# Scan weights and weight rows prepared by the host, and a new order of scalar copies, q/k norm and PSUM banks in a two-layer attention, scan and expert kernel

## The diff under test

The host lays out every weight so that a partition's part of a load is one contiguous row. It also spreads B and C over their block positions, with zeros between. The factor (lam_bar - 1)/lam is multiplied into C instead of B, by GpSimd in both layers (`ssm_outputs`); B comes as it is loaded. TensorE's transposes of B and C, VectorE's scaling and masking, and ScalarE's copies of B go. In layer 0 ScalarE scales all of `hT`. The query and key/value products use the bank pairs 6 and 4 in turn, and the transposes three banks. ScalarE does `gelu_square(0)` behind `q_out(1)` and `bu_out(7)` behind `gate(5)`; VectorE does `qk_norm` ahead of `tile(10)`; TensorE does `scores(0)` and `gate(5)` ahead of `outputs(2, 0)`. The start's transfers change order: rows of u between the two halves of the turned x, b and c behind x.

```diff
-                    for u, w in enumerate((w_gate, w_up)):
+                    for u in range(2):
                         if 0 < n < UNITS_A:
                             sp.wait_ge(free_a[2 * k - 2 + u], (l + 1) * A_FIRST)
-                        sp.dma_start(gate_up_unit(k)[:, :, u, :], w[lq, :, :, c:c + D]).then_inc(gate_up_loaded[k], 16)
+                        part = slice(u * A_SIZE, (u + 1) * A_SIZE)
+                        sp.dma_start(gate_up_rows(k)[:, part], w_gate_up[lq, c, :, part]).then_inc(gate_up_loaded[k], 16)
...
+            def ssm_outputs(l):
+
+                pool.wait_ge(c_loaded, upto(l, c_loaded, 16))
+                f_re, f_im, less_re, less_im = (bc(ssm_par[:, l, i, :], 2, 2 * GRP) for i in (1, 2, 3, 4))
+                c_re, c_im = craw[:, 0, :, :], craw[:, 1, :, :]
+                for i, (c, f) in enumerate(((c_re, f_re), (c_im, f_im), (c_re, less_im), (c_im, less_re))):
+                    pool.tensor_tensor(cprod[:, i, :, :], c, f, ALU.mult).then_inc(pool_chain, done.add())
+                pool.wait_ge(pool_chain, done.n)
+                if l:
+                    pool.wait_ge(down_free[3], l * B_USES[3])
+                planes = [cT[:, i, :, :].rearrange("p m (q s) -> p (m q) s", s=2 * GRP) for i in range(3)]
+                for dst, first, second, op in ((0, 0, 1, ALU.subtract), (1, 1, 0, ALU.subtract), (2, 2, 3, ALU.add)):
+                    pool.tensor_tensor(planes[dst], cprod[:, first, :, :], cprod[:, second, :, :], op).then_inc(ssm_c_sbuf, 1)
+
...
+            pool.wait_ge(first_factors_ready, 2)
 
             for l in range(DEPTH):
+                ssm_outputs(l)
...
-                if l + 1 < DEPTH:
...
-                    pool.wait_ge(b_loaded, upto(l + 1, b_loaded, 16))
-                    f_re, f_im = (bc(ssm_par[:, l + 1, i, :], 2, GRP) for i in (1, 2))
-                    for dst, fa, fb, op in ((0, f_re, f_im, ALU.subtract), (1, f_im, f_re, ALU.add)):
-                        pool.tensor_tensor(bbar[1][:, dst, :, :], braw[1][:, 0, :, :], fa, ALU.mult).then_inc(pool_chain, done.add())
-                        pool.tensor_tensor(btmp[1][:, dst, :, :], braw[1][:, 1, :, :], fb, ALU.mult).then_inc(pool_chain, done.add())
-                        pool.wait_ge(pool_chain, done.n)
-                        pool.tensor_tensor(bbar[1][:, dst, :, :], bbar[1][:, dst, :, :], btmp[1][:, dst, :, :], op).then_inc(pool_chain, done.add())
...
-                        pool.tensor_tensor(bwide[1][dst].rearrange("p j (g i) -> p j g i", g=2), bc(bbar[1][:, dst, :, :], 2, 2),
-                                           bc(own_group[:, :].rearrange("p (g i) -> p g i", g=2), 1, STILES), ALU.mult).then_inc(b_scaled, 1)
...
+                first_hT(0, hT_sbuf_low)
...
-                act.wait_ge(first_gains_loaded, 16)
+                first_hT(1, hT_sbuf_high)
+
+            def first_hT(half, ready):
+
+                act.wait_ge(first_xT_loaded[half], 16)
+                for c in range(half * KC // 2, (half + 1) * KC // 2):
+                    act.activation(hT[:, c, :], xT[:, c, :], ACT.Copy, scale=gains_of(0)[0][:, c:c + 1]).then_inc(ready, 1)
...
-                def c_out():
-
...
-                        dve.wait_ge(ssm_wT_psum, upto(l, ssm_wT_psum, 1 + i))
...
-                        STT(out=dst, in0=src, scalar=1.0 - 2 * i, in1=own, op0=ALU.mult, op1=ALU.mult).then_inc(ssm_c_sbuf, 1)
...
-                    TS(cT[:, 1, :, :], cT[:, 0, :, :], -1.0, None, ALU.mult).then_inc(ssm_c_sbuf, 1)
...
-                def scale_b():
-
...
-                        TTN(bbar[0][:, dst, :, :], b_re, fa, ALU.mult).then_inc(dve_chain, done.add())
-                        TTN(btmp[0][:, dst, :, :], b_im, fb, ALU.mult).then_inc(dve_chain, done.add())
-                        dve.wait_ge(dve_chain, done.n)
-                        TTN(bbar[0][:, dst, :, :], bbar[0][:, dst, :, :], btmp[0][:, dst, :, :], op).then_inc(dve_chain, done.add())
-                        dve.wait_ge(dve_chain, done.n)
-                        TTN(bwide[0][dst].rearrange("p j (g i) -> p j g i", g=2), bc(bbar[0][:, dst, :, :], 2, 2),
-                            bc(own_group[:, :].rearrange("p (g i) -> p g i", g=2), 1, STILES), ALU.mult).then_inc(b_scaled, 1)
...
-                if l == 0:
-                    scale_b()
...
-                c_out()
...
@@ -912,14 +876,14 @@
                 gate(0)
                 bu_out(3)
                 gate(1)
-                gelu_square(0)
                 lora_turn()
-                gelu(0)
                 q_out(0)
                 bu_out(4)
                 q_out(1)
+                gelu_square(0)
                 kv_out(0)
                 bu_out(5)
+                gelu(0)
                 kv_out(1)
                 qk_square()
                 gelu_square(1)
@@ -930,9 +894,9 @@
                 gate(4)
                 qkT_out(0)
                 qkT_out(1)
-                bu_out(7)
                 exps(0)
                 gate(5)
+                bu_out(7)
                 shares(0)
...
@@ -1339,15 +1269,15 @@
                 skip(0)
                 shared_key()
                 tile(6)
+                tile(7)
                 gelu_cube(0)
-                tile(7)
+                tile(8)
                 gelu(0)
-                tile(8)
                 tile(9)
                 skip(1)
+                qk_norm()
+                gelu_cube(1)
                 tile(10)
-                gelu_cube(1)
-                qk_norm()
                 gelu(1)
                 tile(11)
...
 
-
-                def ssm_weights():
-
-                    pe.wait_ge(c_loaded, upto(l, c_loaded, 16))
-                    for i in range(2):
-                        for m in range(CH_T):
-                            last = pe.transpose(bank(C_BANKS[i], m * P, (m + 1) * P),
-                                                craw[l][:, i, m, :, :].rearrange("p d s -> p (d s)"), ident[:, :])
-                        last.then_inc(ssm_wT_psum, 1)
-                    for i in range(2):
-                        pe.wait_ge(b_scaled, upto(l, b_scaled, i + 1))
-                        for m in range(CH_T):
-                            last = pe.transpose(bank(B_BANKS[i], m * P, (m + 1) * P),
-                                                bwide[l][i][:, m * QPT:(m + 1) * QPT, :].rearrange("p j s -> p (j s)"), ident[:, :])
-                        last.then_inc(ssm_wT_psum, 1)
 
...
@@ -1681,20 +1594,20 @@
                     pe.wait_ge(lora_ready, upto(l, lora_ready, 2 * TT))
                     pe.wait_ge(qkv_sbuf, upto(l, qkv_sbuf, 2 * TT))
                     for c in range(QC + KVC):
-                        if c >= 2:
-                            pe.wait_ge(loraT_sbuf, upto(l, loraT_sbuf, c - 1))
+                        if c >= 3:
+                            pe.wait_ge(loraT_sbuf, upto(l, loraT_sbuf, c - 2))
                         for tt in range(TT):
                             src = lora[:, tt, c:QR:QC] if c < QC else lora[:, tt, QR + c - QC:QR + KVR:KVC]
-                            last = pe.transpose(bank(6 + c % 2, tt * P, (tt + 1) * P), src, ident[:, :])
+                            last = pe.transpose(bank(TURN_BANKS[c % 3], tt * P, (tt + 1) * P), src, ident[:, :])
...
@@ -1703,11 +1616,9 @@
                 def kv_up(tt):
 
                     pe.wait_ge(wukv_loaded, (l + 1) * 16)
-                    pe.wait_ge(q_sbuf, upto(l, q_sbuf, 4))
-                    if tt:
-                        pe.wait_ge(kv_sbuf, upto(l, kv_sbuf, 4 * tt))
+                    pe.wait_ge(q_sbuf, upto(l, q_sbuf, 2 * tt + 2))
                     for i in range(2):
-                        last = group(bank(6 + i), lambda c: loraT[:, QC + c, tt * P:(tt + 1) * P],
+                        last = group(bank(UP_BANKS[tt] + i), lambda c: loraT[:, QC + c, tt * P:(tt + 1) * P],
...
+                    if g == 2:
+                        pe.wait_ge(kv_sbuf, upto(l, kv_sbuf, 8))
...
@@ -1875,10 +1786,10 @@
                 gate(4)
                 qk_turn(0)
                 qk_turn(1)
+                scores(0)
+                gate(5)
                 outputs(2, 0)
                 inputs(7)
-                scores(0)
-                gate(5)
                 scores(1)
                 probs_turn(0)
                 gate(6)
```

More of the change, by code:

```diff
@@ L158, in build @@
         first_u_loaded = ctx.enter_context(nc.semaphore("first_u_loaded"))
-        first_xT_loaded = ctx.enter_context(nc.semaphore("first_xT_loaded"))
+        first_xT_loaded = [ctx.enter_context(nc.semaphore(f"first_xT_loaded{i}")) for i in range(2)]
         small_loaded = ctx.enter_context(nc.semaphore("small_loaded"))
@@ L297, in build @@
         bT, cT = ssm_w[:, 0:2, :, :], ssm_w[:, 2:5, :, :]
-        all_gains = sb("all_gains", [P, DEPTH, 2 * KC + QC + KVC])
+        PAR, GAINS = 3 * DEPTH * STILES, DEPTH * (2 * KC + QC + KVC)
+        given = sb("given", [P, PAR + GAINS])
+        ppar = given[:, 0:PAR].rearrange("p (i w) -> p i w", i=3)
```

(114 more changed lines are left out.)

98 lines of the change are left out of this document (26 added, 72 removed).

## What the kernel has to compute

```python
for l in range(2):
    proj = rmsnorm(x, norm_mix_g[l]) @ w_in[l]                 # 384 + 256 + 32 + 512 + 2048 columns
    q_c, kv_c, k_r, u, gates = split(proj)
    # attention: q = rmsnorm(q_c) @ w_uq, kv = rmsnorm(kv_c) @ w_ukv, 8 heads of 96, q/k norm per head,
    # rotary part of 32, block-causal softmax, values of 64, then w_attn_proj
    y_attn = mla_branch(q_c, kv_c, k_r, ...)
    # scan: 32 groups of 16 channels, each a 64-dim complex state
    lam_bar = exp(lam * dt)
    b_bar = ((lam_bar - 1.0) / lam)[..., None] * b
    bu = einsum('blgi,gpi->blgp', u, b_bar)
    states = associative_scan(combine, (lam_bar, bu))
    y = einsum('blgp,gip->blgi', states, c).real + d_skip * u
    vg = gelu(y) @ w_glu[l]
    y_ssm = vg[..., :1024] * sigmoid(vg[..., 1024:])
    merged = sigmoid(gates[0]) * y_attn + sigmoid(gates[1]) * y_ssm
    x = x + merged @ w_out[l]
    h = rmsnorm(x, norm_ffn_g[l])
    # top-1 of 4 expert groups, top-2 of its 8 experts; 32 SwiGLU experts of width 256
    x = x + hier_moe(h, ...)
```

## The kernel as it stood

| what | value |
|---|---|
| time, 3 runs | 929.09 us median (928.07 to 932.4) |
| profiled execution | 931.82 us, span 930.0 us |
| TensorE busy | 780.7 us, 84% |
| VectorE busy | 405.9 us, 44% |
| ScalarE busy | 178.5 us, 19% |
| GpSimd busy | 37.4 us, 4% |
| moved by DMA | 259.10 MB, mean 279 GB/s |

### Its profile

One profiled execution on the slowest core, in us unless ns is written; L12 is line 12 of the kernel. 1 busy time (PEld: TensorE's weight loads), 2 busy tenths in 40 slices (PEclk: granted clock), 3 DMA queues, 4 the chain that ended last, 5 costly groups with the idle time before them and its releaser, 6 DMA issues.

```text
span 930.0 us, 10224 instructions
## 1 busy us (share of the span) xinstructions
PE 780.7 (84%) x4040; PEld 390.2 (42%) x4040; DVE 405.9 (44%) x927; ACT 178.5 (19%) x441; POOL 37.4 (4%) x96
## 2 busy tenths in 40 slices
PE   5995989999989975687689989799998997687576
PEld 4652445444454431233256444454446452333132
DVE  5969997713252110110069799792306120111011
ACT  3221434420111100010031232443002110110001
POOL 4000000400100000000020000000001000000000
PEclk9997999999999988988999999999999998988899
DMA  9720422089679999999993242014994999999995
GB/s 341 289 90 1 181 90 91 1 316 404 245 272 411 409 409 408 409 409 409 408 395 137 91 173 97 20 72 160 399 389 168 373 408 409 410 409 409 409 408 215
DMA packets 76435, 259.10 MB, mean 279 GB/s; under 512 B 3424, under 2 KB 5600, under 8 KB 75872
## 3 DMA queue, kind: packets, MB, share of 16 engines
q1 hardware_dynamic: 75952, 258.33, 71.4%
q10 hardware_dynamic: 432, 0.07, 0.0%
HBM read 257.34 MB, written 1.05 MB: 278 GB/s over the span
## 4 chain that ended last, share of the span: by engine, by line
PE 44%; SPq 23%; DVE 16%; DMA 12%; issue 3%; ACT 2%; DVEq 0%; ACTq 0%
PE psum L1599 16%; SPq L553 11%; SPq L587 6%; PE psum L1943 6%; DMA arena<-in_w_exp_up 6%; DMA ringB<-in_w_exp_down 5%; PE psum L2008 5%; PE psum L1830 3%; SPq L575 3%; SPq L572 3%; PE psum L1997 3%; DVE arena L1266 2%; PE psum L1651 2%; PE psum L2023 2%; DVE arena L1285 1%
## 5 line engine op out<-in xcount | busy, mean ns | idle before, releaser
L1599 PE MATMUL psum<-ringA,hT 128*128 128x512 f32 (+1 forms) x384 | 149.6, 546 | 0.8 <-issue 0.8
L2008 PE MATMUL psum<-ringA,arena 128*32 128x512 f32 x640 | 88.2, 703 | 48.2 <-DMA ringA<-in_w_exp_up 46.8
L1599 PEld LDWEIGHTS psum<-ringA,hT 128*128 128x128 f32 x384 | 68.6, 190 | 75.9 <-issue 75.9
L1513 DVE SCALAR_TENSOR_TENSOR arena<-arena,psum 128x256 f32<-128x256 f32 x16 | 6.7, 421 | 213.4 <-ACT arena L988 213.4
L1599 PE MATMUL psum<-ringA,arena 128*128 128x512 f32 (+1 forms) x176 | 74.6, 581 | 2.0 <-ACT arena L814 1.1
L2008 PE MATMUL psum<-arena 128*32 128x512 f32 x384 | 49.1, 656 | 26.7 <-DMA arena<-in_w_exp_up 24.2
L2008 PEld LDWEIGHTS psum<-ringA,arena 128*32 128x32 f32 x640 | 24.9, 126 | 110.4 <-issue 110.4
L1997 PEld LDWEIGHTS psum<-arena 128*128 128x128 f32 x512 | 61.3, 200 | 19.9 <-issue 19.9
L1997 PE MATMUL psum<-arena 128*128 128x128 f32 x512 | 63.9, 285 | 6.6 <-issue 4.0
L1943 PE MATMUL psum<-ringA,hT 128*128 128x512 f32 x128 | 56.8, 596 | 1.6 <-ACT hT L965 1.2
L1599 PEld LDWEIGHTS psum<-ringA,arena 128*128 128x128 f32 x176 | 34.0, 196 | 40.3 <-issue 34.1
(11 more groups left out here) (252 smaller groups left out, 933.7 us busy)
## 6 DMA issues: line engine op xcount, KB each, us to landing
ringA<-in_w_exp_gate SPq DMA_DIRECT2D x20, 2048.0 KB, 20.1
ringA<-in_w_exp_up SPq DMA_DIRECT2D x20, 2048.0 KB, 23.6
ringB<-in_w_exp_down SPq DMA_DIRECT2D x14, 2048.0 KB, 22.2
arena<-in_w_exp_gate SPq DMA_DIRECT2D x12, 2048.0 KB, 22.8
arena<-in_w_exp_up SPq DMA_DIRECT2D x12, 2048.0 KB, 24.1
ringA<-in_w_in SPq DMA_DIRECT2D x23, 1024.0 KB, 7.9
arena<-in_w_exp_down SPq DMA_DIRECT2D x6, 2048.0 KB, 24.1
ringA<-in_w_glu SPq DMA_DIRECT2D x8, 1024.0 KB, 8.9
```

The lines of the kernel that those rows point to most:

```text
L1599: last = mm(dst, lhs(c), rhs(c), start=c == 0, stop=c == n - 1, **kw)
L2008: last = mm(psum[e * SLOT:(e + 1) * SLOT, par, :], gathered[:, c0 + c, e * SLOT:(e + 1) * SLOT], unit[:, e, :, c, :], start=c0 + c == 0, s ...
```

## On the chip

The kernel now needs 2.7% less time.

| what | before | after |
|---|---|---|
| time, 4 runs each | 930.54 us median (928.07 to 932.4) | 905.68 us median (903.43 to 907.6) |
| ratio, 95% interval | | 0.9734 [0.9698, 0.9769] |
| span of the profiled execution | 930.0 us | 904.3 us |
| VectorE busy | 405.9 us | 409.9 us |
| GpSimd busy | 37.4 us | 49.4 us |

The kernel became about 25 us faster. A few executions, of the kernel before too, took 1129 to 2748 us; the ratios here leave them out, and no median moves by 1 us with them.

A forecast was written before the change was run, and what follows sets the result against it. TensorE and VectorE were taken to bound the mixing stages in turn, and transfers at 409 GB/s the expert stage. 929.1 - 10.9 (layer 0) - 9.6 (layer 1) - 2 (loads) = 906.6 us; predicted 907, range 897 to 917.

The forecast's parts named there:

- 20.5 us to the mixing stages: Mixing stages of both layers: claimed gains of 10.9 us in layer 0 and 9.6 us in layer 1.
- the term of the loads: Expert stage: whole rows laid out by host may carry more than 409 GB/s, counted as 2 us.
- The scan work that left the opening: Opening of layer 0: B scaling, turning of B and C and masking go; first projection pieces and scan start 2.8 us earlier.
- the forecast 1.5 us: Opening of layer 1: only the C masking stands there, and its going gains about 1.5 us.
- The wait of 9.94 us ahead of the low-rank turns: Layer 0, TensorE at 83.33 us: the wait goes, but TensorE meets the scan instead, so 9.94 us is not kept.
- `outputs(2)` can move no more than the last scan tile that it reads: Layer 0, 139.90 us: it waited for scan tile 11; VectorE is filled up to there, so it moves only 2.8 us.
- the 7 forecast: Layer 0, q/k norm at 117.99 us: claimed to come some 7 us earlier.
- One gate projection (16 matmuls, 7.03 us) moved ahead of `outputs(2)`: Mixing stages: turns, scores(0) and gate(5) fit ahead of outputs(2), counted as 7.0 us in each layer.
- 10.9 were forecast: Layer 0 gain, summed as 2.8 + 7.0 + 1.1 = 10.9 us.
- 9.6 were forecast: Layer 1 gain, summed as 1.5 + 7.0 + 1.1 = 9.6 us.
- Behind it TensorE works without a gap: Behind outputs(2) in layer 0: TensorE has no further gap, so the layer keeps its whole 10.9 us gain.
- The way to the slower side: Rival: GpSimd's C products slow VectorE, ScalarE holds back scan input copies, both gains go; 932 us; slower given 0.03.

## Review

### Why the time was right and its make-up was not

**The forecast was 907 us and the time 905.7, but the sum was right only as a sum.** It gave 20.5 us to the mixing stages and 2 us to faster loads. By the traces the stretches up to the long GLU blocks gained 7.6 us and the stretches behind them, with the expert weights, 18.1. Two misses of opposite sign met, and that they nearly cancelled was luck.

**The main cause is the length of the weight rows.** Before, the expert weights arrived in rows of 4 KB and the transfers, which set the pace of the expert stages, ran at 409 GB/s; with 16 KB rows they ran at 427. With the new weight layouts alone, everything else as before, the kernel took 913.5 us against 932.0, 17.4 us by the ratio of 0.9813 and most of the 24.8 us of the whole change. With the old layouts put back into the changed kernel it took 922.9 us. It is the row and not the region: with the changed kernel's transfers each still reading one contiguous megabyte or two, but in rows of 4 KB, the kernel took 923.2 us and its unbroken transfers ran at 408 to 412 GB/s. With 8 KB rows they ran at 421 GB/s.

**The step that failed first was the term of the loads, 2 us, put there without a row.** It measured 17.4 us by the run with the new layouts alone, and 18.1 by the traces. What a change of rate is worth could be read before. The window from 200 to 460 us of the kernel before:

```profile
200.00:460.00 260.00, 210.54 (x1262) 98.61 (x1260) 51.53 (x133) 26.18 (x73) 4.16 (x2) 0.94 0.97 381
```

That is 99 MB (260 us at 381 GB/s); TensorE's longest waits there are for these transfers. Each per cent of rate is 2.4 us there, and there are two such stages. At 427 instead of 409 the same bytes take 232 us instead of 242, an estimate of 10 us for each stage; 9.5 and 8.6 were gained. What the page before could not give was the rate of long rows. It needed a kernel that has them.

The Trainium skill (DMA: Bandwidth & Descriptors, "Where 436 GB/s comes from") puts the ceiling of the SBUF ports at 435 GB/s. The trace agrees: 427 GB/s is 98% of it, and none of the forty slices of the kernel after is above 430. The same page ("Specifications") gives 512 bytes as the smallest transfer for line rate. Here the two differ and the measurement decides: rows of 4 KB, eight times as long, ran at 409 GB/s and rows of 16 KB at 427.

**The scan work that left the opening: right for TensorE in layer 0, 2.9 us where 2.8 were forecast.** The first input products of the scan moved from 27.81 to 24.89 us:

```profile
27.81 1.13 PE L1795 MATMUL psum<-arena,ssm_w 32*128 32x256 f32 x8 [0.78 <-ACT ssm_w L763]
```

```profile
24.89 1.13 PE L1708 MATMUL psum<-arena,ssm_w 32*128 32x256 f32 x8 [0.98 <-DVE arena L1121]
```

VectorE's first scan instruction did not come earlier; it came at 33.98 us, 33.47 before. Beside GpSimd's new C products the work ahead of it took 8.6 us instead of 4.2 (the last section has the rows). Behind this VectorE waits in both kernels for the statistics of the low-rank norm, before until 58.05 us and after only until 55.11, so the 2.9 us still got through.

**In layer 1 the forecast 1.5 us did not come, and here the failing step is that the C products were taken to cost VectorE nothing.** The first scan tile, before and after:

```profile
482.18 1.29 DVE L1266 TENSOR_TENSOR arena<-turn_tab 128x512 f32<-128x512 f32 x2
...
486.43 1.27 DVE L1285 TENSOR_TENSOR_SCAN arena<-ssm_par,arena 128x256 f32<-128x256 f32 x2
```

```profile
465.46 2.13 DVE L1197 TENSOR_TENSOR arena<-turn_tab 128x512 f32<-128x512 f32 x2
...
475.95 1.27 DVE L1216 TENSOR_TENSOR_SCAN arena<-ssm_par,arena 128x256 f32<-128x256 f32 x2
```

Counted from the squares of x (473.83 and 458.64 us), the tile begins 1.5 us earlier, but its scan comes 4.7 us later, as it takes 10.5 us instead of 4.2 to get there. VectorE has less waiting left in this layer than in layer 0. In the tile that `outputs(2)` reads last the scan stands 114.1 us behind the squares in both kernels: the waits that went, about 4.6 us, and the earlier start paid for the slow tile. With the rows alone and the scan weights built as before, the first scan stood 12.6 us behind the squares, as in the kernel before, and not 17.3. TensorE had its own loss there, the projection behind the first input products, which took 5.04 us instead of 3.72 for the same 16 matmuls. The granted clock of that stretch was below full speed:

```profile
450.00:475.00 25.00, 22.85 (x117) 14.38 (x118) 16.52 (x33) 7.60 (x15) 9.16 (x7) 0.93 0.99 407
```

The kernel before has 1.00 there. What let the clock fall was not isolated. The projection took 3.72 us with the new rows alone and also with the old rows under the rest of the change, and 4.95 to 5.41 in the four kernels that have both 8 or 16 KB rows and the new scan weights.

**The wait of 9.94 us ahead of the low-rank turns went, and its time was not kept: right.** TensorE met the scan again at `outputs(1)` (3.57 us of waiting at 93.71) and at the q/k norm (2.85 us at 122.49), as the prediction had it. That `outputs(2)` can move no more than the last scan tile that it reads held in layer 0: its last product started at 138.95 us before and at 136.01 after, 2.9 us earlier. In layer 1 it did not move, as said. The q/k norm began 10.0 us earlier in layer 0, the 7 forecast and the 2.9 of the opening.

**One gate projection (16 matmuls, 7.03 us) moved ahead of `outputs(2)`, the third group of scan outputs: right as far as it was followed.** The second score product stood at 151.11 us before and at 140.40 after, 10.7 us earlier where 10.9 were forecast. In layer 1 it came 7.5 us earlier where 9.6 were forecast.

**"Behind it TensorE works without a gap": this step failed.** The 10.7 us at the second scores were 5.7 us one gate later, and in layer 1 the 7.5 became 1.9; these are the gains of the two mixing stages. The next work of TensorE is the turn (transpose) of the first attention probabilities. They need the row sums of the exponentials. VectorE does the reciprocal of these sums behind half a scan tile. Before, `gate(5)` (7.03 us) stood between scores and turn and hid that; once it had moved ahead, VectorE was the bound. The timeline after shows it, from VectorE's end with the row maxima on:

```profile
138.22 0.17 DVE L1183 TENSOR_SCALAR norm<-norm 128x2 f32<-128x2 f32 x1
138.29 1.29 DVE L1197 TENSOR_TENSOR arena<-turn_tab 128x512 f32<-128x512 f32 x2
...
139.03 0.20 ACT L816 ACTIVATION_READ_ACCUMULATOR arena<-psum,norm 128x1 f32 x1
...
143.84 0.18 DVE L1189 RECIPROCAL norm<-norm 128x4 f32<-128x4 f32 x1
144.05 1.28 ACT L825 ACTIVATE arena<-arena,norm 128x128 f32<-128x128 f32 x4 [2.40 <-DVE norm L1189]
```

ScalarE had the sums at 139.2 us and VectorE came to them at 143.84. TensorE stood 2.95 us, and then the clock took more, in 5 us windows:

```profile
140.00:145.00 5.00, 2.05 (x16) 1.32 (x12) 4.86 (x11) 2.03 (x6) 0.00 (x0) 1.00 0.79 334
145.00:150.00 5.00, 5.00 (x10) 2.33 (x10) 4.76 (x14) 2.85 (x12) 0.00 (x0) 0.66 0.02 5
```

TensorE was busy for 2.05 of 5 us, and in the next 5 us the granted clock was 0.66 of 2.4 GHz on average, a mix of the levels of 2.4 and 1.2. The gate behind the turn took 8.62 us instead of 7.04, and 9.46 in layer 1, where the wait was 2.75 us. With the row sums put ahead of the scan half tile the waits were 0.43 us, both gates took 7.04 us, and the kernel took 897.3 us, 0.9646 of before instead of 0.9734. That shows both the wait and the slow gate to be consequences of where the row sums stand.

**The way to the slower side came in part.** The prediction had a rival: GpSimd's C products slow VectorE and ScalarE holds the scan's inputs back, so that both gains go and the time ends at 932 us. The first half came. The slower tile cost VectorE 4.3 us in layer 0, where it stood idle later anyway (8.12 us before, still 4.67 after), and 6.2 us in layer 1, where it used up the forecast 1.5. The second half did not show: VectorE never waited for the input copies.

**What stays open.** The share of the order alone: 6.0 us by the traces, and by the times anything from 0.3% to 1.9%. The bank pairs and the three turn banks were not tried alone, and neither were the C products on GpSimd. With the row sums first, the stretches up to the GLU blocks are 8.2 and 6.8 us shorter than before, and not the 10.9 and 9.6 of the forecast; what is left over was followed only as far as the layer 1 opening and the slower opening of that execution.

### What to carry to other kernels

Where transfers bind a stage, multiply its bytes by the change of rate before anything else is costed: 4% of rate on two stages of 99 MB was worth more than all reordering of three engines. When work is moved ahead of a wait, look at what it was hiding: the next consumer's inputs may come from an engine that had seemed to have time. A new gap in TensorE can cost more than its own length, here 1.6 and 2.4 us more in the next gate behind gaps of under 3. Not each one does: with the four moves undone TensorE stood 2.94 us ahead of `outputs(2)` in layer 0, and the matmuls behind it ran at full speed (1.93 us for the 32, 7.03 for the gate). And work given to an idle engine can slow a busy one beside it, so ask whether that one has waiting ahead.

### What had not been expected of the hardware

- A transfer's rate still depends on the row length from 4 to 16 KB: 409, 421 and 427 GB/s at 4, 8 and 16 KB. Over the 16 DMA engines that is 160, 311 and 614 ns for a row; the line through the first and the last has 9 ns for each row and tends to 433 GB/s, and it forecast the middle one. What the 9 ns are made of no run shows.
- Two-input products of VectorE were slowed beside GpSimd's products, others were not. At 22.98 to 32.00 us of the changed kernel GpSimd does its seven instructions on C:

```profile
22.98 4.54 POOL L682 TENSOR_TENSOR arena<-arena,ssm_par 128x512 f32<-128x512 f32 x4 [0.63 <-POOL turn_tab L673]
24.41 1.09 DVE L1121 TENSOR_TENSOR arena<-psum,arena 128x256 f32<-128x256 f32 x3
...
25.41 2.65 DVE L1197 TENSOR_TENSOR arena<-turn_tab 128x512 f32<-128x512 f32 x2
27.59 4.41 POOL L688 TENSOR_TENSOR ssm_w<-arena 128x512 f32<-128x512 f32 x3
28.10 1.37 DVE L1199 TENSOR_TENSOR arena<-arena 128x256 f32<-128x256 f32 x1
```

  The table products took 2.65 us for two, against 1.29 alone, and a 256-element product 1.37 against 0.42. Those with one input in PSUM kept their 0.4 us (three in 1.09). Layer 1 shows the same at 465.76 to 475.63 us, with 2.13 us for the two table products. The Trainium skill (SBUF — State Buffer, "Who interferes with whom") says that a VectorE instruction with two SBUF inputs contends with a GpSimd instruction that reads SBUF, and that one with at most one SBUF input does not, outside the two-port modes. The trace agrees.
